# Issuing the score matmuls of the long attention units twice

### Which function is being tuned?

```python
def _diff_attn(q, k, v, lam):
    ...
    def block(qi):
        s = jnp.einsum('bqhmd,bkhmd->bhmqk', qi.astype(F32), kf) * (DH ** -0.5)
        p = jax.nn.softmax(s, axis=-1)
        a = p[:, :, 0] - lam * p[:, :, 1]
        return jnp.einsum('bhqk,bkhe->bqhe', a, vf)
    ...
```

### Which lines change?

The three matmuls that write the scores of a map of a long unit (512, 512 and 256 columns) are issued, and then issued again with the same operands into the same columns. Each starts its columns anew, so the second set overwrites the first with the same values. The signal that the scores are there is given by the last of the six. Short units are as they were.

```diff
@@ -511,7 +511,7 @@
                     q.wait_ge("mask", h, m)
             qs = slice(t * 128, (t + 1) * 128)
             if kind == 0:
-                for (c0, n) in ((0, 512), (512, 512), (1024, 256)):
+                for (c0, n) in 2 * ((0, 512), (512, 512), (1024, 256)):
                     mm = e.matmul(K.bank(3 * m, 3)[:, c0:c0 + n], lhsT=Qt[0:68, qs], rhs=Kt[0:68, c0:c0 + n], start=True, stop=True)
             else:
                 c0 = 1280 + 256 * ((t - 8) // 2)
```

### Where does the old version spend its time?

One profiled execution on the slowest core, in us unless ns is written; L12 is line 12 of the kernel. 1 busy time (PEld: TensorE's weight loads), 2 busy tenths in 40 slices (PEclk: granted clock), 3 DMA queues, 4 the chain that ended last, 5 costly groups with the idle time before them and its releaser, 6 DMA issues.

```text
span 2298.5 us, 26207 instructions; the slowest of 8 cores (2269.6 to 2298.5 us)
## 1 busy us (share of the span) xinstructions
PE 1518.3 (66%) x7964; PEld 776.6 (34%) x7964; DVE 1290.5 (56%) x2478; ACT 790.8 (34%) x1551; POOL 84.0 (4%) x126
## 2 busy tenths in 40 slices
PE   0128788876911810277666666665937998999986
PEld 0023334333401500133333443333414444444433
DVE  0266564666876877538776677775872322111158
ACT  0252222223301600235766666664224332111111
POOL 0000000001200000010000000000000000000000
PEclk9658777877955965586565555556978999999998
DMA  8901322336900300077111122211361111222243
GB/s 146 190 32 33 79 67 77 108 108 160 192 26 15 107 21 0 24 164 131 35 32 45 29 48 42 49 44 37 101 154 41 19 28 30 47 38 40 43 144 128
DMA packets 81177, 164.22 MB, mean 71 GB/s; under 512 B 37448, under 2 KB 43336, under 8 KB 74384
## 3 DMA queue, kind: packets, MB, share of 16 engines
q0 software_dynamic: 23568, 61.82, 16.5%
q1 hardware_dynamic: 57472, 100.73, 13.6%
HBM read 169.37 MB, written 51.79 MB: 96 GB/s over the span
## 4 chain that ended last, share of the span: by engine, by line
PE 39%; DVE 34%; issue 11%; ACT 6%; DMA 6%; SPq 2%; DVEq 1%; POOL 0%; ACTq 0%; POOLq 0%
PE m_ps L696 7%; DVE m_q L1333 4%; DVE m_zz L1331 4%; DVE m_X L1335 4%; PE m_ps L611 4%; PE m_ps L685 4%; DVE m_X L1395 3%; PE m_ps L531 3%; DMA m_X<-xin 3%; DVE m_X L1132 3%; PE m_ps L515 3%; PE m_ps L648 3%; PE m_ps L457 2%; DVE m_nmx L1381 2%; DVE m_stats L1090 2%
## 5 line engine op out<-in xcount | busy, mean ns | idle before, releaser
L742 ACT ACTIVATE m_Y<-m_ps 128x640 bf16<-128x640 bf16 (+4 forms) x304 | 190.1, 654 | 391.1 <-PE m_ps L531 139.2
L1381 DVE TENSOR_REDUCE m_nmx<-m_ps 128x1 f32<-128x1280 f32 (+1 forms) x192 | 216.4, 1132 | 94.7 <-PE m_ps L515 57.5
L936 ACT ACTIVATE m_X<-m_ps,m_nmx 128x1280 bf16<-128x1280 f32 (+1 forms) x192 | 200.1, 1042 | 17.1 <-DVE m_nmx L1381 16.4
L515 PE MATMUL m_ps<-m_X 68*128 68x512 bf16 (+1 forms) x384 | 153.7, 535 | 40.4 <-ACT m_X L936 37.7
L696 PE MATMUL m_ps<-m_X,m_wr 128*128 128x512 bf16 x768 | 175.3, 382 | 2.4 <-DMA m_X<-m_U 2.4
L531 PE MATMUL m_ps<-m_identb,m_X 128*128 128x128 bf16 x704 | 86.8, 297 | 132.4 <-DVE m_X L1395 111.8
L481 PE MATMUL m_ps<-m_identf,m_X 128*96 128x128 f32 x8 | 2.8, 427 | 236.2 <-DVE m_X L1335 235.6
L1513 DVE SCALAR_TENSOR_TENSOR m_Y<-m_ps,m_bfno,m_X 128x512 bf16<-128x512 f32 x48 | 36.0, 751 | 216.5 <-PE m_ps L696 216.5
L742 ACT ACTIVATE m_X<-m_ps 128x128 f32<-128x128 f32 (+3 forms) x216 | 86.2, 426 | 131.1 <-PE m_ps L457 39.7
L531 PEld LDWEIGHTS m_ps<-m_identb,m_X 128*128 128x128 bf16 x704 | 65.7, 133 | 177.1 <-issue 176.9
L1395 DVE SCALAR_TENSOR_TENSOR m_X<-m_X,m_cmb 128x1280 bf16<-128x1280 bf16 (+1 forms) x96 | 114.8, 1196 | 10.1
(11 more groups left out here) (183 smaller groups left out, 2535.6 us busy)
## 6 DMA issues: line engine op xcount, KB each, us to landing
m_X<-xin SPq DMA_DIRECT2D x24, 512.0 KB, 8.2
m_wr<-wmod POOLq DMA_DIRECT2D x12, 1024.0 KB, 21.7
m_wr<-win_e POOLq DMA_DIRECT2D x12, 1024.0 KB, 12.0
m_wr<-win_o POOLq DMA_DIRECT2D x8, 1024.0 KB, 14.5
m_wr<-wfno POOLq DMA_DIRECT2D x8, 1024.0 KB, 10.0
nk<-m_X SPq DMA_DIRECT2D x24, 256.0 KB, 2.1
nv<-m_Y SPq DMA_DIRECT2D x24, 256.0 KB, 2.9
zs<-m_Y SPq DMA_DIRECT2D x16, 384.0 KB, 2.7
```

Source lines behind the costliest of these rows:

```text
L515: mm = e.matmul(K.bank(3 * m, 3)[:, c0:c0 + n], lhsT=Qt[0:68, qs], rhs=Kt[0:68, c0:c0 + n], start=True, stop=True)
L742: e.activation(out=out, in_=in_, func=AF.Copy, scale=scale).then_inc(*q.up(*label))
L936: e.activation(out=K.Pm[i % 2][m][:, 0:n], in_=K.bank(3 * m, 3)[:, 0:n], func=AF.Exp, bias=K.nmx[:, c:c + 1], scale=1.0, accum_out=K.Z[:, ...
L1381: e.reduce_max(out=K.nmx[:, c:c + 1], in_=K.bank(3 * m, 3)[:, 0:256 if kind else 1280], axis=AX.X, negate=True).then_inc(*q.up("nm", i, m))
```

### How long did it take before?

| | |
|---|---|
| time, median of 3 | 2286.08 us (2282.81 to 2372.52) |
| profiled execution | 2300.02 us; span of the slowest core 2298.5 us |
| spans of the cores | 2269.6 to 2298.5 us |
| TensorE, matmuls | 1518.3 us busy, 66% |
| VectorE | 1290.5 us busy, 56% |
| ScalarE | 790.8 us busy, 34% |
| mean granted TensorE clock | 0.754 on the slowest core, 0.773 on the highest |
| score matmuls of the long units (line 515) | 384, 153.7 us busy, first 1051.7 us, last 1568.2 us |

### Faster or slower?

Slower: a run takes 3.2% more time than it did.

| | before | after |
|---|---|---|
| time, median | 2285.26 us | 2360.94 us |
| ratio, 95% interval | | 1.0325 (1.031 to 1.0341) |
| attention stretch on core 7, first to last long score matmul | 516.5 us | 592.6 us |
| TensorE busy in it | 343.7 us (67%) | 485.9 us (82%) |
| mean granted clock in it | 0.57 | 0.52 |

The kernel is 3.25% slower, by 76 us, and the attention stretch is longer by the same 76 us. The spans of the two profiled executions differ by 58 us only, since the one before had happened to come 16 us later to attention (1051.7 against 1035.7 us), at a clock of 0.73 against 0.76 in the stages ahead of it, which the change does not touch. In some executions of every kernel here the cores of one die run at a lower clock and take some per cent longer; ratios leave these out.

What follows compares the result with a forecast made beforehand. The prediction took the 6.2 us round trip as the bound before, TensorE if doubled at the low clock; with the clock alternating, 0.8 us more in 64 units, about 50 us, took 2286 to 2336 us, range 2272 to 2390.

Steps and rivals of the forecast that it cites:

- At the low clock TensorE becomes the bound, at 7.4 us a unit, 1.7 us more: Long attention units: if the clock stays low, TensorE needs 7.4 us, 1.7 us more per unit, 109 us in 64.
- a mean of 5.7 us a unit: Long attention units before the change: average about 5.7 us, a head's 67 us less some 22 for four short units.
- Doubled and slow, TensorE is busy all the time, so the clock should rise: Long attention units: constant TensorE work at the low clock raises it; raised, busy about 4 of 5.7 us, it falls again.
- The clock alternates, 0.8 us more a unit, about 50 us: Long attention units: clock higher somewhat under half the time, unit at 6.4 to 6.7 us, 0.8 us more, times 64.
- At the high clock a round is 5.7 us: Long attention units: if the clock stays high, the round trip falls to some 5.7 us, no change.
- The strongest way to the other side: Attention stage: clock held high, VectorE's about 5 us the bound, 0.7 us less per unit, 2240 us; faster by over 2%: 0.09.

Runs made afterwards that it cites:

- the full-row set ahead of map 0 alone: Against the run with 128-partition first sets on both maps: that set only ahead of map 0, map 1 issued once; 2281.9, 2306.16, 2309.16, 2348.57 us, no ratio.

### Why was the prediction right in direction and too small in size?

The forecast was slower, 2336 us in a range of 2272 to 2390; it was 2361 us, 76 us more than before where 50 were forecast.

**Main cause, shown.** The second score set of map 1 lies in the round trip of every long unit: transposes, scores of map 1, their maximum on VectorE, the combination on VectorE, the next transposes. There six matmuls now hold the chain for 2.15 us at the lower clock level, where three held it for about 1.08. At that level an ordinary round, from one unit's transposes to the next unit's, took 6.19 us before, 6.24 with only map 0 issued twice, 7.26 with only map 1, and 7.26 with both. Issuing only map 1 twice gave a ratio of 1.0327, the whole change 1.0325; only map 0, 1.0064. In the attention stretch VectorE's wait for long scores before its maxima rose from 56.3 to 123.7 us, 67 of the 76 us. Per head, from one normalisation on GpSimd to the next, 67.9 us became 77.4: 9.5 us over eight long units, 1.2 us each. Of the 9.5 us, 6.4 stand in the rounds of the long units, and 3.1 at the turn to the next head, where the next long units' scores are written.

**"At the low clock TensorE becomes the bound, at 7.4 us a unit, 1.7 us more": wrong.** This step added up TensorE's work, both second sets with it. The bound stayed the round trip: in an ordinary round of 7.26 us TensorE still waited 0.70 us for the combination, and 1.03 us in one of 8.02 us, in which VectorE also has a head's output to scale. That 7.26 is near 7.4 is luck. The 1.7 us was taken from a mean of 5.7 us a unit, which rests on some 22 us for a head's four short units that no row shows; the round at the low clock was 6.19 us, and the prediction had read 6.2 itself. The two sets were not worth 1.22 us each: map 1's was worth nearly its full length, map 0's went into a hole that had been idle before (1.42 us in one round of the kernel before). So at the low clock the price was 1.07 us a round and not 1.7.

**"Doubled and slow, TensorE is busy all the time, so the clock should rise": the step that failed.** Over the attention stretch it was busy 82% of the time, and 6.00 of 6.00 us in several windows, and in these the clock stayed at 0.50. The mean clock of the stretch fell from 0.57 to 0.52: nine rises among the long units before, none after. The scores read 68 of the 128 partitions. With the first set on 128 partitions of another tensor the clock was 0.72 and the kernel took 2323 us; with the same tensor on 68 partitions, 0.53 and 2355 us. The Trainium skill ("TensorE: Matmul & The Clock Gate", Part 1) says that the clock follows how busy TensorE has recently been. These runs agree with it only in part: at the same matmuls and columns, the stretch that was busy 82% of the time had 0.53 and the one that was busy 71% had 0.72, so the share of busy time alone did not decide.

**"The clock alternates, 0.8 us more a unit, about 50 us": wrong.** The 0.8 us was a mean of a price at the low clock that was too high (1.7) and one at the high clock (0) that never came. The term that was mis-sized is this one; it measured 1.2 us, 76 us in 64 units. That the forecast came as near as it did is in part luck: the price at the low clock was too high, the share of time at the low clock too small, and the two errors worked against each other.

**"At the high clock a round is 5.7 us": borne out, though with the change itself no round ran at it.** In the run with the first set on 128 partitions a round wholly at 1.00 took 5.73 us.

**The strongest way to the other side, the clock held high and VectorE the bound at 2240 us: did not come,** nor in the run with the first set on 128 partitions, in which the clock did rise. There it fell again after holes in TensorE's work (0.46 us busy of 2), and map 1's added set still stood in the chain.

**Not settled:** how the chip weighs the partitions. No run gave the signal after the first three matmuls, so it is not shown how much of map 1's price is the wait for that signal. With the full-row set ahead of map 0 alone the clock was 0.63, and the slowest core of the shorter die took 2277 to 2283 us, against 2277 to 2280 before: the higher clock gained nothing, and which wait took it back was not traced.

### What carries over to other kernels?

Price added work by its place in the round trip and not by the engine's load: of two equal sets on the same engine, one cost nearly all of its length in every round (6.19 us became 7.26), and the other almost nothing (6.24) except where the hole was smaller than the set. Before counting on extra matmuls to lift the clock, look in the trace for stretches in which the same kind of matmul, with the same number of partitions, did so.

### What did the runs show of the hardware?

TensorE can be fully busy and stay at its lower level: 6.00 of 6.00 us busy at a granted clock of 0.50 with scores that read 68 partitions, transposes and value matmuls. At the same matmuls and columns, filling 128 partitions in half of the score matmuls gave 0.72 over the stage, against 0.53 with 68. Eight matmuls that read 128 partitions but write only two rows ran alone on TensorE for 3.57 us, and the clock went from 0.50 to 1.00 during them. A matmul's own time did not depend on the partitions: in one stretch at 1.00, three matmuls on 128 took 0.70 us and three on 68 took 0.71.
